# Attention values with the probabilities as the stationary operand, quotients per query, and a transpose back on TensorE

## What was changed

The masked probabilities of a head and 128 (half, head, query) columns become the stationary operand, and the moving operand is 64 columns of values and one of ones, 65 in all. The results have queries on partitions. VectorE takes the reciprocals of the eight sum columns in one instruction and multiplies all 512 columns by them in another, into a bf16 tile (`on0`, `on1`). TensorE transposes that tile in four pieces (`at`) into columns of the two value banks that the products leave free, and ScalarE copies the result to `ao`. The Ln and Exp on ScalarE are gone. In the order of work, both VectorE steps come right behind the value products, the second mask (`m1`) behind them, and the transposes after the second filler.

```diff
-        out += [f[0], ("m1", t, s), ("pv", t, s - 1)]
+        out += [f[0], ("pv", t, s - 1)]
         if p == 0:
             out.append(("vc", 4 * t + b))
-        out += f[1:2] + [("d0", t, s - 1), ("d1", t, s - 1)] + f[2:3]
-    return out + [("pv", t, 7), ("vc", 4 * t + 4)]
+        out += [("d0", t, s - 1), ("d1", t, s - 1), ("m1", t, s)] + f[1:2] + [("at", t, s - 1)] + f[2:]
+    return out + [("pv", t, 7), ("vc", 4 * t + 4), ("d0", t, 7), ("d1", t, 7)]
...
+            elif key[0] == "at":
+                group(key, [4, 5])
...
-    VX = S("VX", [128, 4, 2, 192], BF16, 57 * KB)
+    VX = S("VX", [128, 4, 2, 2, HD + 1], BF16, 57 * KB)
...
                     for h in range(2):
-                        out = bank(key)[:, h * 256:(h + 1) * 256]
-                        own = VX[:, (B - 1 + h) % 2, p, cols]
-                        pe.matmul(out, lhsT=own, rhs=pt[:, h * 512:h * 512 + 256], start=True, stop=False)
...
+                        own = VX[:, (B - 1 + h) % 2, p, r, 0:HD]
+                        other, at_col = (VX[:, 2, p, r, 0:HD], 768) if h == 0 else (VX[:, 3, p, r, 0:HD], 256)
+                        for g in range(2):
+                            out = bank(key)[:, (2 * h + g) * HD:(2 * h + g + 1) * HD]
+                            pe.matmul(out, lhsT=pt[:, h * 512 + g * 128:h * 512 + (g + 1) * 128], rhs=own, start=True, stop=False)
+                            mm = pe.matmul(out, lhsT=pt[:, at_col + g * 128:at_col + (g + 1) * 128], rhs=other,
+                                           start=False, stop=True)
                     mm.then_inc(sems["mm"], 1)
+
+            def turn_attended(key):
+                t, s = key[1:]
+                free(key)
+                for c in range(4):
+                    mm = pe.transpose(turned_banks()[:, c // 2, (c % 2) * 128:(c % 2 + 1) * 128],
+                                      attended(t, 8 * t + s)[:, c * 128:(c + 1) * 128], ident[:])
+                mm.then_inc(sems["mm"], 1)
...
-                        rec = rec_of(t)[:, n % 2, :]
-                        for r in range(2):
-                            act.wait_ge(*ev("mm", *key, r))
-                            act.activation(out=rec[64 * r:64 * r + 64, :], in_=bank(key + (r,))[64 - 64 * r:128 - 64 * r, :],
-                                           func=AF.Ln).then_inc(sems["logs"], 1)
-                        act.wait_ge(sems["logs"], 2 * n + 2)
-                        act.activation(out=rec, in_=rec, func=AF.Exp, scale=-1.0).then_inc(sems["recip"], 1)
+                    elif stage_ == "at":
...
+                        b, p = divmod(key[2], 2)
+                        copy_out(key, ao[key[1] % 2][:, 4 * p:4 * p + 4, b * 128:(b + 1) * 128].rearrange("p k (h t) -> p h k t", h=2),
+                                 src=turned_banks().rearrange("p h (k t) -> p h k t", k=4))
...
+            def reciprocals(t, s):
+
                 n = 8 * t + s
...
+                dve.reciprocal(out=rec[:, n % 2], in_=value_banks()[:, :, :, 64]).then_inc(sems["recip"], 1)
+
+            def quotients(t, s):
...
+                dve.tensor_tensor(out=attended(t, n).rearrange("p (c r d) -> p r c d", c=4, r=2), in0=value_banks()[:, :, :, 0:64],
+                                  in1=rec[:, n % 2].unsqueeze(3).to_broadcast([128, 2, 4, 64]),
+                                  op=ALU.mult).then_inc(sems["pv_out"], 2)
```

More of the change, by code:

```diff
@@ L28 @@
 HELD = 3
+HD = 65
 UP_AT = (1, 2, 3, 0)
@@ L100, in fillers @@
         y = [("yp", 0, c) for c in range(8 - HELD)]
-        return [[z[0], q[0]]] + [[z[s], q[2 * s - 1], q[2 * s]] for s in range(1, 6)] + [q[11:] + y[0:2], y[2:]]
+        return [[q[0], z[0]]] + [[z[s], q[2 * s - 1], q[2 * s]] for s in range(1, 6)] + [q[11:] + y[0:2], y[2:]]
     held = [("yp", 0, c) for c in range(8)] if t == 1 else out_groups(t - 2)
@@ L116, in attention_order @@
         if s == 0:
[L117 to L120, removed]
+            out += [f[0], ("m0", t, 0)] + ([("at", t - 1, 7)] if t else []) + [("m1", t, 0)] + f[1:]
             continue
@@ L136, in mix_order @@
     held = out_groups(nt - 2)[8 - HELD:]
-    lists[-1] += held[0:1] + [("d0", nt - 1, 7), ("d1", nt - 1, 7)] + held[1:] + [("ya", nt - 1, c) for c in range(8)]
+    lists[-1] += held[0:1] + [("at", nt - 1, 7)] + held[1:] + [("ya", nt - 1, c) for c in range(8)]
     lists[-1] += [("up", 0, c) for c in range(EARLY_UP)] + out_groups(nt - 1)
@@ L279, in build_program @@
     ao = [S("ao0", [128, 8, TT], BF16, 152 * KB), S("ao1", [128, 8, TT], BF16, 0)]
-    rec0 = S("rec0", [128, 2, 512], F32, 176 * KB)
-    rec1 = S("rec1", [128, 2, 512], F32, 184 * KB)
+    on0 = S("on0", [128, 2, 512], BF16, 176 * KB)
+    on1 = S("on1", [128, 2, 512], BF16, 184 * KB)
+    rec = S("rec", [128, 2, 2, 4], F32, 206 * KB + 1408)
     g2 = S("g2", [128, D], F32, 188 * KB)
@@ L344, in tabs_of, with attended, value_banks, turned_banks @@
         return 2 * (n % 2)
-    def rec_of(t):
-        return rec0 if t == 0 else rec1
+    def attended(t, n):
+        return (on0 if t == 0 else on1)[:, n % 2, :]
+    def value_banks():
+        return ps[:, 2048:3072].rearrange("p (r x) -> p r x", r=2)[:, :, 0:4 * HD].rearrange("p r (c e) -> p r c e", c=4)
+    def turned_banks():
+        return psb[:, 4096:6144].rearrange("p (h x) -> p h x", h=2)[:, :, 768:1024]
     def key_slot(B):
@@ L356, in value_slot @@
     def value_slot(i, lo=0, hi=128):
-        return VX[lo:hi, i].rearrange("p a (b c) -> p a b c", b=3)[:, :, 0:3:2, :]
+        return VX[lo:hi, i, :, :, 0:64]
     def value_heads(B, lo=0, hi=128):
@@ L363, in build_program @@
     with contextlib.ExitStack() as st:
-        names = ["mm", "zeroed", "ident", "ssum", "var", "rsq", "u_row", "consts", "pwT", "pws", "masked", "restored", "packs", "kpack", "vpack", "logs",
+        names = ["mm", "zeroed", "ident", "ssum", "var", "rsq", "u_row", "consts", "pwT", "pws", "masked", "restored", "packs", "kpack", "vpack",
                  "recip", "tsum", "tables", "pooled", "pooled_out", "pooled_in", "ga_in", "merged", "relued", "ssum2", "var2",
@@ L549, in _ @@
             sp.wait_ge(*ev("mm", "fa", 1, 7))
-            sp.wait_ge(*ev("out", "pv", 0, 7, 1))
+            sp.wait_ge(*ev("mm", "at", 0, 7))
             for b in range(TB):
@@ L709, in dense @@
                     pe.wait_ge(wab_in[c // 4], 16)
-                    pe.wait_ge(*ev("out", "pv", t, 7, 1))
+                    pe.wait_ge(*ev("out", "at", t, 7))
                     mm = run(key, 8, lambda kc: wab[:, kc, c * 128:(c + 1) * 128], lambda kc: ao[t % 2][:, kc, :])
@@ L761, in values @@
                     pt = PT[:, tabs_of(n) + r, :]
-                    cols = slice(64 * r, 64 * r + 128)
                     for h in range(2):
-                        out = bank(key)[:, h * 256:(h + 1) * 256]
-                        own = VX[:, (B - 1 + h) % 2, p, cols]
-                        pe.matmul(out, lhsT=own, rhs=pt[:, h * 512:h * 512 + 256], start=True, stop=False)
[L767 to L770, removed]
-                    mm.then_inc(sems["mm"], 1)
+                        own = VX[:, (B - 1 + h) % 2, p, r, 0:HD]
[5 more added lines that the diff above has]
+                                           start=False, stop=True)
+                    mm.then_inc(sems["mm"], 1)
+            def turn_attended(key):
[5 more added lines that the diff above has]
+                mm.then_inc(sems["mm"], 1)
             for keys in order:
                 for key in keys:
-                    if key[0] == "tr":
+                    if key[0] == "at":
+                        turn_attended(key)
+                    elif key[0] == "tr":
                         transposes(key)
@@ L899, in _ @@
                                            func=AF.Exp).then_inc(sems["qk_out"], 1)
[L900 to L906, removed]
-                        rec = rec_of(t)[:, n % 2, :]
-                        for r in range(2):
-                            act.wait_ge(*ev("mm", *key, r))
-                            act.activation(out=rec[64 * r:64 * r + 64, :], in_=bank(key + (r,))[64 - 64 * r:128 - 64 * r, :],
-                                           func=AF.Ln).then_inc(sems["logs"], 1)
-                        act.wait_ge(sems["logs"], 2 * n + 2)
-                        act.activation(out=rec, in_=rec, func=AF.Exp, scale=-1.0).then_inc(sems["recip"], 1)
+                    elif stage_ == "at":
+                        if key[2] == 0:
+                            if key[1] == 0:
+                                for h in range(2):
+                                    act.wait_ge(*half_stored("gp", nt - 1, h))
+                            elif key[1] == 1:
+                                act.wait_ge(*ev("mm", "q", nt - 1, 7))
+                            else:
+                                act.wait_ge(*ev("mm", "ya", key[1] - 2, 7))
+                        b, p = divmod(key[2], 2)
```

(30 more changed lines are left out.)

## What the kernel has to compute

```python
# q: 16 heads of 64; k, v: 4 heads of 64 (4 query heads share one); blocks of 128 tokens
# kb, vb: for each block the 16 meta tokens, the previous block and the own block
s = einsum("bnqhgd,bnkhd->bnhgqk", qb, kb) * scale + bias   # window 128, T5 bias
m = maximum(max(s), sink)
p = exp(s - m)
probs = p / (sum(p) + exp(sink - m))
o = einsum("bnhgqk,bnkhd->bnqhgd", probs, vb)
y_attn = o.reshape(B, NB * BLOCK, Q_WIDTH) @ w_attn_br
```

## Baseline

| What | Value |
|---|---|
| Median of 3 runs | 1876.8 us |
| Profiled execution | 1873.59 us |
| Its span, slowest core (page) | 1871.7 us |
| TensorE busy | 1844.6 us (99%) |
| VectorE busy | 575.1 us (31%) |
| ScalarE busy | 722.5 us (39%) |
| GpSimd busy | 527.0 us (28%) |
| TensorE's share of the chain that ended last | 96% |
| Granted TensorE clock, core 1 | 0.997 |
| Attention stage, 640 to 720 us: TensorE, VectorE, ScalarE busy | 79.32, 65.14, 52.21 us of 80 |

### One profiled run, no edit

How to read it: one execution, slowest core, us unless ns; L and a number is a source line. 1 busy time by engine, 2 the same in 40 slices (tenths; PEclk the granted TensorE clock), 3 DMA queues, 4 the chain that set the end, 5 groups by cost and what they waited for, 6 DMA issues and landing times.

```text
span 1871.7 us, 27719 instructions; the slowest of 8 cores (1865.8 to 1871.7 us)
## 1 busy us (share of the span) xinstructions
PE 1844.6 (99%) x9328; PEld 869.3 (46%) x9328; DVE 575.1 (31%) x880; ACT 722.5 (39%) x1186; POOL 527.0 (28%) x617
## 2 busy tenths in 40 slices
PE   7999999999999999999999999999999999999998
PEld 4444444444454444444444444444444444444443
DVE  3122111211277777777750121201112120111202
ACT  4343443344476766666623032130412314031220
POOL 2543344244140000000006143250513416052340
PEclk9999999999999999999999999999999999999999
DMA  9955434434848379684769522203232211222201
GB/s 208 174 150 118 147 119 113 141 104 128 204 101 225 130 225 223 189 193 153 185 205 195 117 90 68 78 16 71 85 68 90 68 50 41 68 91 68 90 1 45
DMA packets 116119, 226.26 MB, mean 121 GB/s; under 512 B 64528, under 2 KB 76944, under 8 KB 109328
## 3 DMA queue, kind: packets, MB, share of 16 engines
q1 hardware_dynamic: 100608, 186.94, 32.1%
q0 software_dynamic: 14944, 36.70, 13.1%
q10 hardware_dynamic: 432, 0.85, 0.2%
HBM read 174.13 MB, written 72.35 MB: 132 GB/s over the span
## 4 chain that ended last, share of the span: by engine, by line
PE 96%; DMA 1%; issue 1%; DVE 1%; POOL 1%; ACT 0%; DVEq 0%; POOLq 0%; SPq 0%; ACTq 0%
PE ps L630 67%; PE ps L795 24%; PE ps L746 2%; PE ps L766 2%; PE ps L770 1%; PE ps L768 1%; DMA xs<-x_own 1%; DMA wv<-w_v 1%; POOL tree L1296 0%; POOL stat L1265 0%; DVE ao L1053 0%; DVE PT L1026 0%; PE ps L646 0%; ACT junk L817 0%; ACT PT L898 0%
## 5 line engine op out<-in xcount | busy, mean ns | idle before, releaser
L630 PE MATMUL ps<-u2T,wup 128*128 128x512 bf16 x2048 | 443.5, 379 | 0.0
L795 PE MATMUL ps<-wdn,arena 128*128 128x512 bf16 x2048 | 443.3, 379 | 0.0
L1392 POOL TENSOR_TENSOR arena<-relu 128x512 bf16<-128x512 f32 x256 | 272.3, 1066 | 170.0 <-ACT relu L837 153.6
L795 PEld LDWEIGHTS ps<-wdn,arena 128*128 128x128 bf16 x2048 | 200.4, 98 | 241.6
L630 PEld LDWEIGHTS ps<-u2T,wup 128*128 128x128 bf16 x2048 | 200.4, 98 | 241.6
L837 ACT ACTIVATE relu<-ps 128x512 f32<-128x512 f32 x256 | 152.7, 597 | 283.2 <-PE ps L630 280.6
L837 ACT ACTIVATE stage<-ps 128x512 bf16<-128x512 f32 x192 | 114.4, 597 | 199.5 <-PE ps L630 196.2
L962 ACT ACTIVATE junk<-xs 128x1024 bf16<-128x1024 f32 x31 | 32.8, 1057 | 403.8 <-DVE xs L1239 403.8
L898 ACT ACTIVATE PT<-ps 128x1024 bf16<-128x1024 f32 x128 | 124.0, 1020 | 96.6 <-PE ps L746 96.4
L1239 DVE TENSOR_TENSOR xs<-xs,ps 128x512 f32<-128x512 f32 x64 | 43.9, 686 | 363.8 <-PE ps L795 363.5
L1404 POOL TENSOR_TENSOR stat<-stat,half 128x1 f32<-128x1 f32 x32 | 17.5, 548 | 431.1 <-DVE stat L1082 423.7
(11 more groups left out here) (128 smaller groups left out, 1648.9 us busy)
## 6 DMA issues: line engine op xcount, KB each, us to landing
xs<-x_own SPq DMA_DIRECT2D x64, 512.0 KB, 10.8
xs<-s_h SPq DMA_DIRECT2D x60, 512.0 KB, 6.8
s_h<-xs SPq DMA_DIRECT2D x32, 512.0 KB, 4.1
out<-xs SPq DMA_DIRECT2D x31, 512.0 KB, 2.7
s_q<-stage SPq DMA_DIRECT2D x16, 512.0 KB, 3.0
s_pooled<-pooled_st SPq DMA_DIRECT2D x8, 1024.0 KB, 5.3
s_ga<-stage SPq DMA_DIRECT2D x16, 512.0 KB, 3.3
s_gp<-stage SPq DMA_DIRECT2D x16, 512.0 KB, 3.0
```

Source lines behind the costliest of these rows:

```text
L630: mm = pe.matmul(o, lhsT=lhs(kc), rhs=rhs(kc), start=(kc == 0), stop=(kc == nk - 1))
L795: mm = pe.matmul(bank(("dn", t, b, hf)), lhsT=arena[:, j * 8 + kc, b * 128:(b + 1) * 128], rhs=wdn[:, j, kc, hf * 512:(hf + 1) * 512], sta ...
L1392: pool.tensor_tensor(out=arena[:, c, :], in0=relu[:, n % 2, :], in1=relu[:, n % 2, :], op=ALU.mult).then_inc(sems["relued"], 1)
```

## Timing with the edit

New time over old: 1.0144, so slower.

The changed kernel takes 1901.54 us (median of 4 runs, 1898.89 to 1903.2) against 1876.26 us for the kernel before: a ratio of 1.0144, 95% interval 1.0125 to 1.0164, by which it is about 27 us slower. Some medians hold runs in which a whole die ran slower; the ratios leave those out, so kernels are compared here by their ratios. The forecast was 1874 us, in 1864 to 1886.

The account below looks back on a forecast made before the run. The prediction took TensorE to bound the attention stage. From 1876.8 us it took 6 us for cheaper steps, added 5 us for transposes waiting on quotients and took 2 us for old waits: 1874 us, range 1864 to 1886 us.

Parts of the forecast that it names:

- TensorE bounds the stage: Attention stage: only TensorE's own time counts; work taken from VectorE and ScalarE buys almost nothing by itself.
- Sixteen products of 65 columns: Value products of each attention step: sixteen with weight loads cost 0.45 to 0.55 us, replacing eight taking 0.87 us.
- four transposes: Added to each attention step: 0.22 to 0.30 us, from eight transposes that took 0.61 us with their drain.
- The transposes wait: TensorE waits for the quotient behind one filler: 0.2 to 0.3 us in some steps, about 5 us in all.
- The 21 steps named: Three steps of eight in seven tiles, where transposes were to wait 0.2 to 0.3 us; elsewhere nothing.
- The old waits fall away: TensorE's former waits in the attention stage, on quotients and the Ln/Exp pair, disappear, saving 2 us.
- The sum: Whole kernel: 1876.8 - 6 (64 steps) + 5 (transpose waits) - 2 (old waits) = 1874 us.
- The strongest way to slower: Value products: probability loads not hidden, each step grows 0.3 to 0.6 us, kernel about 1900 us; no separate chance given.

## Afterwards

### Why the prediction was wrong

The change made the kernel slower by 1.44% (1.25 to 1.64), about 27 us, where I forecast 2 us less and at most 1886 us. **The main cause is a collision of transfers outside the attention code.** A load of 1 MB of gates, which the fourth tile of the attention stage needs 22 us after its issue, took 31 to 37 us on four of the eight cores, where it had taken 6.5 to 11.2 us before; TensorE stood still for 9 to 15 us there, and on the slowest core started again at half its clock. In its way were casts of weights: GpSimd starts one of 1 MB and a copy of 2 MB within memory 2 us behind it. Which of the two weighs more was not separated. Two runs show it. With nothing of the change, but these casts released some 8 us earlier, the old kernel's load took 30 to 36 us on all cores and the kernel became 0.88% slower, 16.5 us. With the casts spread over the tiles, the changed kernel's excess fell from 1.44% to 0.65%, so the collision is 0.79%, about 15 us; the old kernel with the same spread casts did not move (1.0000). The other 0.65%, about 12 us, is the price of the change itself, above all the waits of the transposes for the quotient.

Point by point:

- *TensorE bounds the stage, so that only its own time counts, and work taken from VectorE and ScalarE buys almost nothing.* The second half held: VectorE is busy 34 us less, ScalarE 76 us less, and nothing came of it. The first half is the step that failed. A stage in which TensorE is 99% busy hides every transfer as long as it lands in time, and I did not ask how near the loads were to being late. The gate load took up to 11 us before the change; with the casts ahead of it, it took 30 to 36 us in the old kernel and TensorE waited 9.5 to 15.4 us, so it had some 21 us.
- *Sixteen products of 65 columns cost 0.45 to 0.55 us in place of 0.87, and four transposes 0.22 to 0.30.* Right for the products: 0.48 us, 0.030 us each. The transposes took 0.22 us where they did not wait and 0.34 us behind a wait.
- *The transposes wait 0.2 to 0.3 us in three steps of eight in seven tiles, 5 us in all, elsewhere nothing.* Right in mechanism, wrong in size: 15.7 us of idle time in 26 steps on the slowest core. The 21 steps named had 11.1 us of it, 0.42 us in most and 1.7 us in one. In such a step the transposes started 0.58 us after the filler ahead of them would end. The quotient did end 2.54 us after the first filler, as forecast (some 2.5 us), but TensorE was ready at 2.21 and not at 2.3 us, and nothing stood in the forecast for the 0.25 us from the end of the quotient to the transposes. And elsewhere was not free: 3.5 us of the waits were in the first tile, the longest 2.1 us, and 1.0 us at the end of the second.
- *The old waits fall away.* Right, and small: 2.3 us on the core looked at.
- *The sum.* With measured terms: products -0.39 x 64 = -25.0, transposes 38 x 0.22 + 26 x 0.34 = +17.2, idle time +15.6, the drain ahead of each of 26 waits 26 x 0.16 = +4.2, a new wait for a copy +0.7, old waits -2.3, together +10.4 us. The stage measured 7.7 us longer on that core with the casts spread, and the kernel 12 us. So even without the collision the forecast of 2 to 3 us less missed, by the size of the waits: 5 us were forecast for them, and they cost 15.6 us of idle time and some 4 us of drain.
- *The strongest way to slower: loads of probabilities that do not hide behind 65 columns, about 1900 us.* The time came out there, by luck and not for the reason: the loads did hide.

Why the collision came with this change is shown in part. The load and the casts share the 16 DMA engines: in 20 us of the load's flight on the slowest core the casts' queue moved 101 packets of 22.6 KB in 94.6% of the engines' time, and the queue of the loads 95 packets of 5.2 KB. On each of the four cores that waited the load landed 1 to 6 us before the core's own 2 MB copy did. The Trainium skill, "DMA: Bandwidth & Descriptors", Queues, rings and completion order, says that an engine goes round between the queues it has work for, a packet at a time; the near-equal counts agree.

By the rows it matters whether the load is through before the casts' packets come. On the four late cores it was not, and what was queued ahead of it was slower: a store issued some 9 us before it, and landed before the core's own casts were issued, took 9.6 to 10.8 us, against 6.8 to 7.6 on the other four, and the store issued 0.5 us before it took 9.2 to 15.3 us, against 5.3 to 7.9 and 3.4 to 6.3 in the old kernel. With the transposes one filler later, this last store took 10.1 and 10.4 us on the two cores that waited and 5.4 to 6.4 on the rest. A slow queue alone did no harm: with the casts two steps later such stores took up to 9.2 us, and every gate load of the fourth tile landed within 12.5.

What slowed that queue stays open. The cores that collide reach the place late, at 689 to 694 us of their own time against 684 to 687, and the casts of a neighbouring core, already running, would fit. The Trainium skill, "HBM Reference", Specifications (TRN2), says that the two cores of a domain share its bandwidth. The rows agree only in part: in the changed kernel each late core trails its neighbour in number by 5 to 9 us of its own time, but with the transposes one filler later a core that trailed by 5.3 us had its load after 13.0 us, and two neighbours that issued it 0.1 us apart took 23.2 and 28.0. No run tests it.

The lateness has two sources. What sets the four cores apart is there at the start of the stage: they issued its first gate load at 531.4 to 536.8 us, the others at 526.8 to 529.4, and these four alone had waited 1.5 to 5.2 us for a load of branch weights (0.3 us at most elsewhere). The old kernel has that wait too, 3.3 and 1.3 us on two cores, without harm. The other source is the change. The waits of the transposes are alike on all cores, 14.8 to 15.7 us, and make all of them later: the four cores without a collision issued the fourth gate load at 684.4 to 687.3 us, and the eight of the old kernel at 678.7 to 684.8. With the transposes one filler later, their waits fell from 15 to 0.4 us, the collision struck two cores in the profile and not four, and the kernel fell to 1.0038, though 8.3 us came back as waits of the products for ScalarE's copy. How much of the lateness belongs to each stays open. The change also swaps the two fillers of the stage's first step, which the lines of the diff above leave out; no run has that alone.

### What to carry to other kernels

When a change shifts the timing of a tuned kernel, list the transfers that land just in time as well as the engine's own sum: for each, the time from issue to need, and what else is issued within its flight. A product followed at once by its dependent transpose on the same in-order engine needs the whole chain between them counted, with every small instruction and gap and whatever stands ahead in the other engine's queue. And when the cores of a run stop agreeing, look at what differs between them first: here four cores waited 8.6 to 15.1 us for gates and four not at all, while the waits of the transposes were alike on all eight.

### What the runs showed of the hardware

- Matmuls with a new 128 x 128 stationary operand each run 0.030 us apart at 65 columns at the full clock (sixteen in 0.48 us): loads of that size hide behind 65 columns. Four 128-column transposes take 0.22 us in a full stream and 0.34 us after a wait. The Trainium skill, "TensorE: Matmul & The Clock Gate", Back-to-back issue gap, gives columns / 2.4 + 2.5 ns as the gap of an isolated matmul on a warm engine, which for 65 columns is an estimate of 0.0296 us by that page; these products agree with it in a stream. It gives 81 ns for a stream at 128 columns, where the transposes here took 0.055 us each.
- A 1 MB load that takes 6.5 to 11.2 us with the casts issued 2.3 us behind it took 30 to 36 us on every core when they were issued some 6 us ahead of it: some 8 us in the order of issue cost some 25 us of flight.
- When a queue of large packets and one of small ones ran side by side, they moved about as many packets (101 and 95), so the one with 22.6 KB packets had 94.6% of the engines' time and the one with 5.2 KB packets 10.3%.
- After TensorE had stood still for 15.1 us on the slowest core the granted clock was 0.50 (1.2 GHz) through 735 us, 0.83 in the next 5 us and 1.00 after; its first eight 512-column matmuls took 3.57 us instead of 1.73, so the wait cost about 17 us in all (the distance to a core without it grew from 9.0 to 26.5 us over the tile, 17.5 us). The Trainium skill, "TensorE: Matmul & The Clock Gate", What's actually happening, gives 1.2 GHz as the clock of an idle engine; the trace agrees.
